# An expert-choice MoE kernel: a column-sorted copy of x for the gather, and merged routing operations

## The chip, the cores and the metric

One Trainium2 chip, one core. The metric is the device time of one execution in microseconds; of the kernel before there are three runs. TensorE, VectorE (DVE), ScalarE (ACT), GpSimd (POOL) and the DMA engines run side by side and meet at semaphores. All arithmetic that this text speaks of is float32.

## The reference

Two blocks of two layers each, on x of 256 tokens by 1024 columns. The change lies in the second block, whose layers end in a mixture of experts in which each of 16 experts picks its own 32 tokens:

```python
def expert_choice_ffn(xn, w_router, w_gate, w_up, w_down):
    B, S, D = xn.shape
    cap = EC_CAPACITY * S // N_EXPERTS                       # 2 * 256 // 16 = 32
    aff = jax.nn.softmax((xn @ w_router).astype(jnp.float32), axis=-1)
    g, idx = lax.top_k(aff.swapaxes(1, 2), cap)
    bidx = jnp.arange(B)[:, None, None]
    xs = xn[bidx, idx]
    hid = jax.nn.silu(jnp.einsum('becd,edf->becf', xs, w_gate)) * jnp.einsum('becd,edf->becf', xs, w_up)
    y = jnp.einsum('becf,efd->becd', hid, w_down) * g[..., None].astype(xn.dtype)
    return jnp.zeros_like(xn).at[bidx, idx].add(y)
...
for l in range(DEPTH):                                       # DEPTH = 2
    ...
    h = h + o @ w_out[l]
    h = h + expert_choice_ffn(rms_norm_2(h, ffn_norm[l]), w_router[l], w_gate[l], w_up[l], w_down[l])
return rms_norm_2(h, final_norm)
```

Gate, up and down are 1024 by 1024 for each expert: 12.6 MB an expert, 201 MB a layer, 403 MB in both, of some 614 MB that the kernel reads.

## The kernel before

**Engines and signals.** Every engine has its own program, written out in order; an engine waits with `e.wait_ge(*V("Pm0", l))` until VectorE (P is TensorE, A is ScalarE, G is GpSimd, D a DMA) has passed the step of that name. SyncE issues nearly all loads, in the fixed order of a list, and waits ahead of each until its place in memory is free; a load that waits holds up those behind it. PSUM has eight banks that TensorE takes in turn.

**Weight places.** A block is 512 rows of one matrix, 2.097 MB; an expert has two of gate, two of up and two of down. They go into a ring of five places and, in the expert phase, seven more that hold other things at first: `combine`, `dispatch`, `outputs`, `rest` and `late` are used once a layer, `more` and `hT` are used again like the ring. `first_blocks` says which of the first twelve blocks goes where, and in which order they are asked for. `rest` is made of four pieces, and SyncE waits for the last value product of the attention (`pv2` 7) ahead of it, as ahead of `dispatch` and `outputs`; ahead of `combine` it waits for `pv2` 4, ahead of `more` for the last transposed scores (`pT2` 15), ahead of `hT` for the router's last product.

**From x to the first product** (`z_turn`, `z_route`, `experts`). x stands in SBUF with tokens on the partitions, `x4[:, t, h, q, c]` with column 512h+4q+c of token tile t; the contraction runs over c as a separate index, so that a block's rows of one c are read with a step of four elements. TensorE transposes x (`tr`, line 709) and multiplies it with the router's weights. VectorE takes the maximum and subtracts it, ScalarE the exponential, VectorE sum, reciprocal and product (`aff`). TensorE transposes `aff` to experts by tokens, VectorE finds the 32 largest of each expert in four rounds of `max` and `match_replace`, which writes -1 over what it found, and marks them with `is_lt` 0 (`chosen`). TensorE turns the marks back (`sel`) and counts them with a triangular product (`slot`), so that each chosen token has its place 1 to 32. VectorE builds `Pm`: for each token, expert and place 1 where the token stands there, times the token's norm factor; `Pm0` is the part of the first four experts, then comes that of the other twelve. TensorE gathers with products of x by `Pm` (`gather`, eight column groups c, two token tiles, each float32 product two instruction rows): `xs0` holds four experts' tokens, in two halves of four groups; VectorE evacuates the first half, ScalarE the second, times the norm's gain (`fncol`). Then `gate_up(0)` multiplies: its first half reads the first half of `xs0` and two blocks of gate and up, which are let go behind it, its second half the others.

**Spare products.** `spare` puts products of the identity on TensorE in places where it waits; their results are never read. `SPARE` says how many in each of the two layers.

**The steady phase.** For each expert s: `gate_up(s)`, `down(s-1)`, `hidden(s)`, and the scatter of an earlier expert; behind s = 2 stand the gather for the other twelve experts and the building of the scatter matrices (`rest()` of each engine). At the layer's end VectorE adds the result to x (`x_out`, site "moe").

## Time and profile before

| | us |
|---|---|
| median of three runs | 2193.86 (2193.86 to 2196.22) |
| the profiled execution, whole time | 2191.11 |
| its span in the trace | 2189.7 |
| TensorE busy | 1883.1 (86%) |
| VectorE busy | 912.5 (42%) |
| ScalarE busy | 634.5 (29%) |

The page's second part shows the DMA engines' busy share as 9 of 9 tenths in two long runs of slices, some 1204 to 1587 us and 1806 to 2135 us. These lie in the expert phases of layer 0 and layer 1. TensorE's busy share is lower there than elsewhere, 6 or 7 tenths. A busy share of TensorE counts products at either level of its clock, so it doesn't say by itself how near the engine is to its limit.

To read it: find first which engine the others wait for in the long phases, then go to the stretches between them and follow the engines instruction by instruction.

### The profile page before, as it was taken

The numbers are of one execution on the slowest core, as the hardware profiler recorded it, in microseconds if no ns is written. First come the engines' busy times: TensorE is split into PE (matmuls) and PEld (weight loads), VectorE is DVE, ScalarE is ACT, GpSimd is POOL, SyncE is SP. The second block draws the span as 40 slices with busy tenths as digits, with TensorE's granted clock in tenths as the row PEclk, the third lists the DMA queues.
The fourth block names the chain that finished last, engine by engine and source line by source line (L and its number), as shares of the span: only waits on it lengthen the run. The fifth ranks groups of instructions, "written<-read, shape, count | busy, mean of one in ns | idle before, by whom it ended". The sixth has DMA issues, their size and how long they took to land.

```text
span 2189.7 us, 31044 instructions
## 1 busy us (share of the span) xinstructions
PE 1883.1 (86%) x12852; PEld 1254.5 (57%) x12852; DVE 912.5 (42%) x1536; ACT 634.5 (29%) x1098; POOL 43.2 (2%) x46
## 2 busy tenths in 40 slices
PE   6999999999999999999899766666798997666666
PEld 3887888987888889988655322112275652212212
DVE  3675576645576676646753100000068520000001
ACT  3244235535245235534441100000055310000001
POOL 0001000000002000000000000000000000000000
PEclk9999999999999999999999988788899998878788
DMA  9565348556533354554558999999983789999997
GB/s 335 217 231 193 117 154 309 192 192 233 190 138 133 120 187 156 193 192 82 220 215 350 429 426 427 427 426 428 419 270 120 307 366 425 428 426 426 427 427 325
DMA packets 119750, 617.50 MB, mean 282 GB/s; under 512 B 18448, under 2 KB 21434, under 8 KB 86586
## 3 DMA queue, kind: packets, MB, share of 16 engines
q1 hardware_dynamic: 119034, 613.85, 70.8%
q8 instruction: 103, 1.69, 0.3%
q10 hardware_dynamic: 576, 1.66, 0.2%
q14 instruction: 37, 0.30, 0.0%
HBM read 614.44 MB, written 1.05 MB: 281 GB/s over the span
## 4 chain that ended last, share of the span: by engine, by line
PE 60%; DMA 27%; DVE 8%; ACT 2%; issue 1%; SPq 0%; POOL 0%; DVEq 0%; ACTq 0%
PE pb L706 57%; DMA ring<-in_w_up_dram 18%; DMA ar<-in_w_up_dram 4%; DMA hT<-in_w_up_dram 3%; PE pb L709 2%; DVE ar L1640 2%; DVE ar L1648 2%; DMA ring<-in_w_down_dram 1%; DMA ring<-in_ada_w_dram 1%; DVE small L1656 1%; DVE ar L1644 1%; DVE ar L1652 1%; ACT ar L2442 1%; DVE small L1644 0%; ACT hp L2442 0%
## 5 line engine op out<-in xcount | busy, mean ns | idle before, releaser
L706 PE MATMUL pb<-ring,ar 128*32 128x512 f32 (+2 forms) x2144 | 407.0, 734 | 179.9 <-DMA ring<-in_w_up_dram 101.6
L706 PE MATMUL pb<-ar 64*64 64x64 f32 (+10 forms) x3752 | 460.9, 371 | 75.7 <-DMA ring<-in_w_up_dram 69.2
L2446 ACT COPY ar<-pb 128x512 f32<-128x512 f32 (+2 forms) x195 | 112.8, 579 | 916.5 <-PE pb L706 865.4
L1652 DVE COPY ar<-pb 128x512 f32<-128x512 f32 (+5 forms) x98 | 58.7, 599 | 734.2 <-PE pb L706 721.3
L706 PEld LDWEIGHTS pb<-ar 64*64 64x64 f32 (+5 forms) x3752 | 214.7, 144 | 241.7 <-issue 224.2
L706 PEld LDWEIGHTS pb<-ring,ar 128*32 128x32 f32 (+1 forms) x2144 | 105.5, 133 | 394.9 <-issue 385.7
L706 PE MATMUL pb<-hT,ring 128*128 128x256 f32 x1024 | 235.4, 386 | 0.4 <-ACT ar L2442 0.4
L706 PEld LDWEIGHTS pb<-hT,ring 128*128 128x128 f32 x1024 | 193.0, 192 | 33.6 <-issue 7.8
L1640 DVE TENSOR_TENSOR ws<-ring,ws 128x1024 fp32r<-128x1024 f32 x128 | 156.9, 1226 | 123.9 <-ACT ws L2446 122.1
L706 PE MATMUL pb<-hs,ws 128*128 128x256 f32 x1536 | 186.0, 283 | 3.7 <-ACT aux L2446 1.5
L706 PEld LDWEIGHTS pb<-hs,ws 128*128 128x128 f32 x1536 | 184.7, 192 | 5.6 <-ACT aux L2446 1.7
L706 PE MATMUL pb<-ws,h1s 128*128 128x512 f32 x768 | 175.8, 390 | 0.0
L2446 ACT CAST ws<-ring 128x1024 fp32r<-128x1024 f32 x128 | 134.2, 1048 | 127.3 <-PE pb L706 123.4
L706 PEld LDWEIGHTS pb<-ws,h1s 128*128 128x128 f32 x768 | 144.0, 188 | 30.8 <-issue 1.0
L706 PE MATMUL pb<-wp,hp 128*128 128x512 f32 (+1 forms) x636 | 140.0, 378 | 3.5 <-DVE wp L1640 1.6
L706 PEld LDWEIGHTS pb<-wp,hp 128*128 128x128 f32 x636 | 113.6, 188 | 28.6 <-DVE wp L1640 4.4
L709 PEld LDWEIGHTS pb<-c,ar 128*128 128x128 f32 (+3 forms) x620 | 73.3, 155 | 66.6 <-issue 39.2
L709 PE MATMUL pb<-c,ar 128*128 128x128 f32 (+3 forms) x620 | 92.9, 285 | 21.3 <-DMA c<-in_c_dram 9.2
L1640 DVE TENSOR_TENSOR wp<-ring,wp 128x1024 fp32r<-128x1024 f32 (+1 forms) x53 | 61.2, 1155 | 54.7 <-ACT wp L2446 53.2
L1648 DVE SCALAR_TENSOR_TENSOR ar<-ar,pb 128x256 f32<-128x256 f32 (+1 forms) x84 | 40.7, 485 | 66.4 <-ACT ar L2442 59.3
L2446 ACT CAST wp<-ring 128x1024 fp32r<-128x1024 f32 (+1 forms) x53 | 52.5, 991 | 53.8 <-PE pb L706 52.5
L706 PE MATMUL pb<-ring,hT 128*128 128x512 f32 x128 | 58.5, 600 | 0.3 <-DVE ar L1648 0.3
(168 smaller groups left out, 1648.0 us busy)
## 6 DMA issues: line engine op xcount, KB each, us to landing
ring<-in_w_down_dram SPq DMA_DIRECT2D x46, 2048.0 KB, 28.2
ring<-in_w_gate_dram SPq DMA_DIRECT2D x42, 2048.0 KB, 28.6
ring<-in_w_up_dram SPq DMA_DIRECT2D x42, 2048.0 KB, 23.4
ring<-in_w_mlp_dram SPq DMA_DIRECT2D x32, 2048.0 KB, 7.8
ring<-in_w_in_dram SPq DMA_DIRECT2D x27, 2048.0 KB, 9.2
ring<-in_ada_w_dram SPq DMA_DIRECT2D x24, 2048.0 KB, 7.9
ar<-in_w_gate_dram SPq DMA_DIRECT2D x12, 2048.0 KB, 27.8
ar<-in_w_up_dram SPq DMA_DIRECT2D x12, 2048.0 KB, 23.9
```

The lines of the kernel that those rows point to most:

```text
L706: return e.matmul(o, l, r, start=start, stop=stop)
L709: return e.transpose(o, i, ident[0:i.shape[0], 0:i.shape[0]])
L1640: return e.tensor_tensor(o, i0, i1, op)
L1644: return e.tensor_scalar(o, i, s1, s2, op0, op1)
L1648: return e.scalar_tensor_tensor(out=o, in0=i0, scalar=s, in1=i1, op0=op0, op1=op1)
L1652: return e.tensor_copy(o, i)
L1656: return e.tensor_reduce(o, i, AX.X, op)
L2442: return e.activation(o, i, fn, scale=scale, **kw)
L2446: return e.copy(o, i)
```

## The change

1. A copy of x, `xG`, with the columns of one c side by side, in ScalarE's order ahead of and behind the exponentials; the gather reads it instead of x. It stands where the first half of place `hT` was; `hT` now consists of the tile hT and of x itself, which is free once it is copied. `x_out` adds the result to the copy and writes x.
2. The second half of the gather (`first(1)`) stands behind the first half of `gate_up(0)`.
3. Routing: the maximum isn't subtracted; the exponential takes it as its bias, reads PSUM and returns the row sums. The marks aren't made; TensorE transposes the top-k's result and VectorE compares while it evacuates. `iota` counts from 1, so that one isn't subtracted. `Pm` is made for both token tiles at once, and the part of the twelve experts behind the evacuation of `xs0`. VectorE evacuates its half of `xs0` in one operation.
4. `rest` is asked for right behind `combine`, once the last scores are done (`s2` 15).
5. `SPARE`: one more ahead of `chosen`, two more ahead of `Pm0`, in both layers.

```diff
 SPARE = {
     ...
-    ("aff",): (2, 2), ("chosen",): (6, 6), ("Pm0",): (1, 1),
+    ("aff",): (2, 2), ("chosen",): (7, 7), ("Pm0",): (3, 3),
 }
...
-    two["iota"] = np.broadcast_to(np.arange(32), (128, 32))
+    two["iota"] = np.broadcast_to(np.arange(1, 33), (128, 32))
...
-                     more=[ar[:, 18432:22528]], hT=[ar[:, 22528:24576], hT[:, :]],
+                     more=[ar[:, 18432:22528]], hT=[hT[:, :], x[:, :]],
...
+        xG = v4(zone(22528, 2048), 2, 2, 4)
...
# TensorE, experts
-                    m = tr(pb[:, 16 * t:16 * t + 16], rt1_[:, 128 * t:128 * t + 128])
+                    m = tr(pb[:, 16 * t:16 * t + 16], rt0[:, 128 * t:128 * t + 128])
...
+                e.wait_ge(*A("x_apart", l, 3))
 
                 def gather(c, e0, n, pb, o):
                     for t in range(2):
-                        m = mm(pb[:, o:o + 32 * n], x4[:, t, c // 4, :, c % 4],
+                        m = mm(pb[:, o:o + 32 * n], xG[:, t, c // 4, c % 4, :],
                                Pm[:, t, e0:e0 + n].rearrange("p e s -> p (e s)"), t == 0, t == 1)
                     return m
-                for h in range(2):
+
+                def first(h):
                     k, pb = bank("xs0", l, h)
...
                     if x_ == 0:
+                        first(0)
                         e.wait_ge(*V("xs0", l, 0))
...
                         if (x_, h) == (0, 1):
+                            first(1)
                             e.wait_ge(*A("xs0", l, 1))
...
# VectorE, x_out
-                        tt(xs_, xs_, pb[:, :], ALU.add).then_inc(*V.up("x", site, l, n))
+                        apart = xG[:, t, h].rearrange("p c q -> p q c")
+                        tt(v4(xs_, 128), apart, v4(pb[:, :], 128), ALU.add).then_inc(*V.up("x", site, l, n))
...
# VectorE, experts
-                for t in range(2):
-                    m = ts(aff[:, t, :], ps("router", l, t)[:, 0:16], mx[:, t:t + 1], None, ALU.subtract)
-                    m.then_inc(*(V.up("logits", l) if t else step()))
+                stt(mx, mx, -1.0, rstd[:, :], ALU.mult, ALU.mult).then_inc(*V.up("logits", l))
                 e.wait_ge(*A("aff_e", l, 1))
-                reduce(smv, aff, ALU.add).then_inc(*step())
...
-                ts(rt1_, rt0, 0.0, None, ALU.is_lt).then_inc(*V.up("chosen", l))
                 e.wait_ge(*P("sel", l))
-                copy(sel, v4(ps("sel", l)[:, 0:32], 2)).then_inc(*V.up("sel", l))
+                ts(sel, v4(ps("sel", l)[:, 0:32], 2), 0.0, None, ALU.is_lt).then_inc(*V.up("sel", l))
...
-                ts(pm, pm, -1.0, None, ALU.add).then_inc(*step())
...
+                def selecting(e0, n, name):
+                    P4 = Pm[:, :, e0:e0 + n]
+                    tt(P4, bc(K2("iota").unsqueeze(1).unsqueeze(1), [128, 2, n, 32]),
+                       bc(pm3[:, :, e0:e0 + n].unsqueeze(3), [128, 2, n, 32]), ALU.is_equal).then_inc(*step())
+                    tt(P4, P4, bc(rstd[:, :].unsqueeze(2).unsqueeze(2), [128, 2, n, 32]), ALU.mult).then_inc(*V.up(name, l))
...
+                selecting(0, 4, "Pm0")
                 e.wait_ge(*P("xs0", l, 0))
-                for c in range(4):
-                    m = gathered(c, 0, 4, ps("xs0", l, 0)[:, 128 * c:128 * c + 128])
-                    m.then_inc(*(V.up("xs0", l, 0) if c == 3 else step()))
+                gathered(xs0, 0, 4, ps("xs0", l, 0)[:, :]).then_inc(*V.up("xs0", l, 0))
+                selecting(4, 12, "Pm")
...
# ScalarE
+            def x_apart(l, n):
+                t, h = n // 2, n % 2
+                act(xG[:, t, h], x4[:, t, h].rearrange("p q c -> p c q"), ACT.Copy).then_inc(*A.up("x_apart", l, n))
+
             def experts(l):
+                e.wait_ge(*P("stat", l, 7))
+                for n in range(3):
+                    e.wait_ge(*V("x", "out2", l, n))
+                    x_apart(l, n)
                 e.wait_ge(*V("logits", l))
                 for t in range(2):
-                    act(aff[:, t, :], aff[:, t, :], ACT.Exp, scale=rstd[:, t:t + 1]).then_inc(*A.up("aff_e", l, t))
...
+                    act(aff[:, t, :], ps("router", l, t)[:, 0:16], ACT.Exp, bias=S("r_mx", 2)[:, t:t + 1], scale=rstd[:, t:t + 1],
+                        accum=S("r_sm", 2)[:, t:t + 1]).then_inc(*A.up("aff_e", l, t))
+
+                e.wait_ge(*V("x", "out2", l, 3))
+                x_apart(l, 3)
...
# SyncE
+                    elif spot == "rest":
+                        e.wait_ge(*P("s2", l, 15))
...
                     elif spot == "hT":
                         e.wait_ge(*P("router", l))
+                        e.wait_ge(*A("x_apart", l, 3))
```

Of `first_blocks` the entry `("gu", 1, 3, "rest")` moves from behind `outputs` to behind `combine`.

TensorE in layer 0, from the spare products behind the router to the first gate/up product (c is the constants' tile, `pb<-c` a spare product, x and ar the gather's source, ring the weights). Before:

```order
L706 MATMUL pb<-c 128x256 x2
L709 MATMUL pb<-c,ar 16x128 x2
L706 MATMUL pb<-c 128x256 x6
L709 MATMUL pb<-c,ar 128x16 x2
L706 MATMUL pb<-ar 128x16
L706 MATMUL pb<-ar,c 128x16
L706 MATMUL pb<-ar 128x16
L706 MATMUL pb<-c 128x256
L706 MATMUL pb<-ar,x 128x128 x16
L706 MATMUL pb<-ring,ar 32x512 x18
```

And now:

```order
L707 MATMUL pb<-c 128x256 x2
L710 MATMUL pb<-c,ar 16x128 x2
L707 MATMUL pb<-c 128x256 x7
L710 MATMUL pb<-c,ar 128x16 x2
L707 MATMUL pb<-ar 128x16
L707 MATMUL pb<-ar,c 128x16
L707 MATMUL pb<-ar 128x16
L707 MATMUL pb<-c 128x256 x3
L707 MATMUL pb<-ar 128x128 x8
L707 MATMUL pb<-ring,ar 32x512 x16
L707 MATMUL pb<-ar 128x128 x8
L707 MATMUL pb<-ring,ar 32x512 x2
```

Three spare products are new, the gather's sixteen products read ar instead of x, and eight of them stand behind the sixteen of the first half product.

ScalarE in layer 0, from the second half of the transposed x (hT) to the first evacuations of the expert phase. Before:

```order
L2442 ACTIVATE ar,sq<-x 128x512 x2
L2442 ACTIVATE hT<-pb,small 128x256 x2
L2442 ACTIVATE ar<-ar,rstd 128x16 x2
L2442 ACTIVATE ar<-pb,small 128x128 x4
L2446 COPY ar<-pb 128x512
```

And now:

```order
L2444 ACTIVATE ar,sq<-x 128x512 x2
L2444 ACTIVATE hT<-pb,small 128x256 x2
L2444 ACTIVATE ar<-x 128x512 x3
L2444 ACTIVATE ar,small<-pb,small,rstd 128x16 x2
L2444 ACTIVATE ar<-x 128x512
L2444 ACTIVATE ar<-pb,small 128x128 x4
L2448 COPY ar<-pb 128x512
```

Three copies of a quarter of x stand ahead of the two exponentials, the fourth behind them.

SyncE in layer 0, the last of the twelve first loads and the first two behind them, with the semaphore that each waits for. Before:

```order
L3035 DMA ar<-in_w_gate_dram 128x4096 [waits pe_attn2]
L3035 DMA ar<-in_w_up_dram 128x4096 [waits pe_attn2]
L3035 DMA ar<-in_w_gate_dram 128x4096 [waits pe_attn2]
L3035 DMA ar<-in_w_up_dram 128x4096 [waits pe_attn2]
L3035 DMA ar<-in_w_up_dram 128x1024 [waits pe_attn2]
L3035 DMA ar<-in_w_up_dram 128x1024 x2
L3035 DMA c<-in_w_up_dram 128x1024
L3035 DMA ring<-in_w_down_dram 128x4096 [waits pe_acc] x2
L3035 DMA ar<-in_w_gate_dram 128x2048 [waits pe_route]
L3035 DMA hT<-in_w_gate_dram 128x2048
L3035 DMA ring<-in_w_gate_dram 128x4096 [waits pe_gu]
```

And now:

```order
L3052 DMA ar<-in_w_gate_dram 128x4096 [waits pe_attn2]
L3052 DMA ar<-in_w_up_dram 128x1024 [waits pe_attn2]
L3052 DMA ar<-in_w_up_dram 128x1024 x2
L3052 DMA c<-in_w_up_dram 128x1024
L3052 DMA ar<-in_w_up_dram 128x4096 [waits pe_attn2]
L3052 DMA ar<-in_w_gate_dram 128x4096 [waits pe_attn2]
L3052 DMA ar<-in_w_up_dram 128x4096 [waits pe_attn2]
L3052 DMA ring<-in_w_down_dram 128x4096 [waits pe_acc] x2
L3052 DMA hT<-in_w_gate_dram 128x2048 [waits act_route,pe_route]
L3052 DMA x<-in_w_gate_dram 128x2048
L3052 DMA ring<-in_w_gate_dram 128x4096 [waits pe_gu]
```

The four pieces of `rest` have moved up behind `combine`, and the last first load waits for ScalarE too.

## Rows read from the trace of the kernel before

**Rows 1.** Chain that ended last, in order of time: start us, us, what.

```profile
1235.93 25.61 DMA ar<-in_w_up_dram
```

**Rows 2.** Windows: each engine's busy us and instructions, TensorE clock, DMA share, GB/s.

```profile
core 0: us, PE busy (x) PEld busy (x) DVE busy (x) ACT busy (x) POOL busy (x), PEclk, DMA share, GB/s
...
1150.00:1152.00 2.00, 2.00 (x7) 1.64 (x6) 1.52 (x5) 0.00 (x0) 0.00 (x0) 0.50 1.00 418
1153.00:1159.00 6.00, 3.60 (x19) 2.62 (x18) 4.30 (x16) 0.00 (x0) 0.00 (x0) 1.00 0.97 411
...
1163.00:1169.50 6.50, 6.50 (x50) 3.95 (x52) 0.79 (x3) 1.47 (x4) 0.00 (x0) 1.00 0.00 0
...
1240.00:1580.00 340.00, 221.85 (x1260) 67.95 (x1260) 17.08 (x34) 17.71 (x34) 0.00 (x0) 0.82 1.01 427
...
1737.00:1743.00 6.00, 5.25 (x14) 4.02 (x14) 4.79 (x17) 0.06 (x1) 0.00 (x0) 0.50 1.02 430
```

**Rows 3.** Timeline of SyncE in layer 0: start us, us, what it issues.

```profile
1169.57 0.33 SPq L3035 DMA_DIRECT2D ring<-in_w_gate_dram  x1
...
1173.01 0.33 SPq L3035 DMA_DIRECT2D ring<-in_w_down_dram  x1
...
1196.02 0.33 SPq L3035 DMA_DIRECT2D ar<-in_w_gate_dram  x1
1218.73 0.33 SPq L3035 DMA_DIRECT2D ring<-in_w_up_dram  x1
```

**Rows 4.** Timeline of VectorE in layer 0, from the router on.

```profile
1147.85 0.51 DVE L1644 TENSOR_SCALAR ar<-pb,small 128x16 f32<-128x16 f32 x2
1149.07 0.19 DVE L1656 TENSOR_REDUCE small<-ar 128x2 f32<-128x32 f32 x1 [0.71 <-ACT ar L2442]
...
1154.66 0.28 DVE L1644 TENSOR_SCALAR ar<-ar 16x256 f32<-16x256 f32 x1
...
1156.67 0.18 DVE L1644 TENSOR_SCALAR small<-small 128x32 f32<-128x32 f32 x1
1156.89 0.62 DVE L1640 TENSOR_TENSOR ar<-ar,small 128x128 f32<-128x128 f32 x2
1157.54 0.61 DVE L1644 TENSOR_SCALAR ar<-ar,rstd 128x128 f32<-128x128 f32 x2
```

**Rows 5.** Timeline of ScalarE in layer 0, over the same stretch.

```profile
1142.87 0.63 ACT L2442 ACTIVATE ar<-x 128x512 f32<-128x512 f32 x1 [1.24 <-DVE x L1648]
1143.41 0.19 ACT L2442 ACTIVATION_READ_ACCUMULATOR ar<-x 128x1 f32 x1
1144.81 0.98 ACT L2442 ACTIVATE hT<-pb,small 128x256 f32<-128x256 f32 x2 [1.22 <-PE pb L709]
1148.39 0.65 ACT L2442 ACTIVATE ar<-ar,rstd 128x16 f32<-128x16 f32 x2 [2.60 <-DVE ar L1644]
1165.98 1.57 ACT L2442 ACTIVATE ar<-pb,small 128x128 f32<-128x128 f32 x4 [16.94 <-PE pb L706]
```

**Rows 6.** Groups by form over the whole span: xcount, busy us, mean ns, idle before.

```profile
L1640 DVE TENSOR_TENSOR x<-x,pb 128x512 f32<-128x512 f32 x8 | 5.5, 686 | 4.3 <-PE pb L706 4.3
...
L1640 DVE TENSOR_TENSOR ar<-ar,c 128x256 f32<-128x256 f32 x8 | 3.4, 424 | 0.3
...
L706 PEld LDWEIGHTS pb<-hT,ring 128*128 128x128 f32 x1024 | 193.0, 192 | 33.6 <-issue 7.8
...
L706 PEld LDWEIGHTS pb<-ar,x 128*128 128x128 f32 x128 | 34.7, 319 | 4.2 <-DVE ar L1644 3.3
```

**Rows 7.** Timeline of TensorE in layer 0: spare products, gather, gate/up product.

```profile
1150.13 4.01 PE L706 MATMUL pb<-c 128*128 128x256 f32 x12
...
1158.21 7.74 PE L706 MATMUL pb<-ar,x 128*128 128x128 f32 x32 [1.27 <-DVE ar L1644]
1165.87 4.06 PE L706 MATMUL pb<-ring,ar 128*32 128x512 f32 x34
```

**Rows 8.** Timeline of TensorE elsewhere: contiguous products in the first block; layer 1's spare products.

```profile
162.84 1.95 PE L706 MATMUL pb<-ar 128*128 128x128 f32 x16
...
1738.14 5.25 PE L706 MATMUL pb<-c 128*128 128x256 f32 x12
```

More of the change, by code:

```diff
@@ L89 @@
     "group": "stat g_sum xg",
-    "route": "router logits aff_e aff affT chosen sel slot Pm0 Pm xn xs0 xs1 PA PW",
+    "route": "router logits aff_e aff affT chosen sel slot Pm0 Pm xn xs0 xs1 PA PW x_apart",
     "norm": "root normed",
@@ L424, in program @@
         blocks, order = {}, []
-        first_blocks = (("gu", 0, 0, None), ("gu", 0, 1, None), ("gu", 0, 2, None), ("gu", 2, 1, "late"), ("gu", 1, 0, "combine"), ("gu", 1, 1, "more"),
-                        ("gu", 1, 2, "dispatch"), ("gu", 0, 3, "outputs"), ("gu", 1, 3, "rest"), ("down", 0, 0, None), ("down", 0, 1, None),
+        first_blocks = (("gu", 0, 0, None), ("gu", 0, 1, None), ("gu", 0, 2, None), ("gu", 2, 1, "late"), ("gu", 1, 0, "combine"), ("gu", 1, 3, "rest"), ("gu", 1, 1, "more"),
+                        ("gu", 1, 2, "dispatch"), ("gu", 0, 3, "outputs"), ("down", 0, 0, None), ("down", 0, 1, None),
                         ("gu", 2, 0, "hT"))
@@ L1492, in z_route @@
                     for t in range(2):
-                        psum.until(psum.at["router", l, t], V, "logits", l)
+                        psum.until(psum.at["router", l, t], A, "aff_e", l, t)
             def experts(l):
@@ L2340, in experts @@
                     own()
-                    e.match_replace(ws_[1 - r % 2], m8, ws_[r % 2], -1.0).then_inc(*step())
-                ts(rt1_, rt0, 0.0, None, ALU.is_lt).then_inc(*V.up("chosen", l))
+                    m = e.match_replace(ws_[1 - r % 2], m8, ws_[r % 2], -1.0)
+                    m.then_inc(*(V.up("chosen", l) if r == 3 else step()))
                 e.wait_ge(*P("sel", l))
-                copy(sel, v4(ps("sel", l)[:, 0:32], 2)).then_inc(*V.up("sel", l))
+                ts(sel, v4(ps("sel", l)[:, 0:32], 2), 0.0, None, ALU.is_lt).then_inc(*V.up("sel", l))
                 pm = S("pm", 32)
@@ L2348, in experts, with gathered @@
                 tt(pm3, v4(ps("slot", l)[:, 0:32], 2), sel, ALU.mult).then_inc(*V.up("slot", l))
-                ts(pm, pm, -1.0, None, ALU.add).then_inc(*step())
-                for e0, n, name in ((0, 4, "Pm0"), (4, 12, "Pm")):
-                    for t in range(2):
-                        m = tt(Pm[:, t, e0:e0 + n], bc(K2("iota").unsqueeze(1), [128, n, 32]),
-                               bc(pm3[:, t, e0:e0 + n].unsqueeze(2), [128, n, 32]), ALU.is_equal).then_inc(*step())
-                    for t in range(2):
-                        m = ts(Pm[:, t, e0:e0 + n], Pm[:, t, e0:e0 + n], rstd[:, t:t + 1], None, ALU.mult)
-                        m.then_inc(*(V.up(name, l) if t else step()))
-                def gathered(c, e0, n, src):
-                    return ts((xs1 if e0 else xs0)[:, c, :], src, fncol[l][:, c:c + 1], None, ALU.mult)
+                def selecting(e0, n, name):
[3 more added lines that the diff above has]
+                    tt(P4, P4, bc(rstd[:, :].unsqueeze(2).unsqueeze(2), [128, 2, n, 32]), ALU.mult).then_inc(*V.up(name, l))
+                def gathered(to, c0, nc, src):
+                    shape = [128, nc, to.shape[2]]
+                    return tt(to[:, c0:c0 + nc, :], v4(src, nc), bc(fncol[l][:, c0:c0 + nc].unsqueeze(2), shape), ALU.mult)
+                selecting(0, 4, "Pm0")
                 e.wait_ge(*P("xs0", l, 0))
-                for c in range(4):
-                    m = gathered(c, 0, 4, ps("xs0", l, 0)[:, 128 * c:128 * c + 128])
-                    m.then_inc(*(V.up("xs0", l, 0) if c == 3 else step()))
+                gathered(xs0, 0, 4, ps("xs0", l, 0)[:, :]).then_inc(*V.up("xs0", l, 0))
+                selecting(4, 12, "Pm")
                 def rest():
@@ L2375, in rest @@
                         e.wait_ge(*P("xs1", l, c))
-                        gathered(c, 4, 12, ps("xs1", l, c)[:, 0:384]).then_inc(*V.up("xs1", l, c))
+                        ts(xs1[:, c, :], ps("xs1", l, c)[:, 0:384], fncol[l][:, c:c + 1], None, ALU.mult).then_inc(*V.up("xs1", l, c))
                     for gp in range(0, 8, 2):
@@ L2913, in rest @@
                         e.wait_ge(*P("xs1", l, c))
-                        gathered(c, 4, 12, ps("xs1", l, c)[:, 0:384]).then_inc(*A.up("xs1", l, c))
+                        gathered(xs1[:, c, :], c, ps("xs1", l, c)[:, 0:384]).then_inc(*A.up("xs1", l, c))
                     for gp in range(1, 8, 2):
```

6 lines of the change are left out of this document (3 added, 3 removed).

## The prediction, made before the changed kernel was run

> **What bounds the kernel now.** I read the chain that ended last first. From the first expert of each second-block layer on, it alternates between a weight transfer that takes 23 to 26 us from issue to landing and a few us of products behind it [rows 1]: TensorE waits for weights. The windows say the same: from 1240 to 1580 us the DMA engines are fully busy at 427 GB/s and TensorE only for 222 of 340 us [rows 2]. So each expert phase is a stream of 2.097 MB blocks, 4.91 us each at that rate, and its end is set by its start. The stream has a hole: between 1163 and 1169.5 us the DMA share is 0.00 [rows 2]. All 12 places are full then, and the next load waits for the first half of the first gate/up product, which lets two ring places go at T = 1169.57 [rows 3]; layer 1 has an empty stretch of the same kind ahead of its own T. Behind T the stream never stops. Whatever moves T moves the end of the layer by as much, unless the stream runs dry later. The work between the router's last product and T is one chain through VectorE, ScalarE and TensorE.
>
> **The change part by part, layer 0.** All durations are from one execution of 2191.11 us.
>
> *Merged routing operations.* The two subtractions of the maximum, 0.51 us [rows 4], become one 128x2 operation; the nearest small one takes 0.18 (1156.67), so -0.33. The two exponentials, 0.65 [rows 5], now read PSUM, take the maximum as a second operand and return their sums. A returned sum ends 0.10 us after its ACTIVATE (1142.87+0.63 against 1143.41+0.19 [rows 5]), so +0.20 for two; the second operand isn't shown, and I take +0.3 in all (bounds +0.2 and +0.5). The sum over the row goes, 0.19 and 0.03 of hand-over: -0.22. The comparison behind the top-k goes: 0.28 and 0.03, -0.31 (it is done in the copy of `sel` instead, same size). The subtraction of one goes: 1156.67 to 1156.89, -0.22. The four operations for `Pm0`, 1156.89 to 1158.15, become two of 256 elements, 0.42 each [rows 6], with 0.03 between: 0.87 for 1.26, -0.39. Sum -1.2 us [rows 4].
>
> *The spare products.* TensorE is in order, so they can eat this. Those ahead of `chosen` go from 6 to 7 (12 to 14 rows), those ahead of `Pm0` from 1 to 3. In layer 0 the 12 rows ran from 1150.13 to 1154.14 [rows 7], at clock 0.50 first and 1.00 from 1153 on [rows 2]; two more at full clock cost 0.43, and they start 0.25 sooner: done at 1154.32, `chosen` at 1154.94-0.56=1154.38. Just hidden. The six rows ahead of `Pm0` take 1.3 us at full clock, about what VectorE takes there (0.19+0.03+0.87 and hand-overs): hidden. In layer 1 the 12 rows ran at 0.50 throughout (1737 to 1743 [rows 2]): 5.25 us [rows 8], 0.44 a row. Fourteen take 6.1 from 1737.9 on and end at 1744.0, where the twelve end at 1743.4: 0.6 late, which eats what is saved before and after it, and layer 1 keeps 0.0 of the 1.2.
>
> *The gather.* Now 32 rows of 128 columns begin at 1158.21 and the gate/up product at 1165.87 [rows 7]: 7.66 us, 0.24 a row. The loads of x, whose elements lie 16 bytes apart, take 0.319 us each, contiguous ones 0.192 [rows 6]; I take the load to set the row. The same shape from contiguous data: 16 rows in 1.95 us at full clock [rows 8]. With half of the gather behind the first half product, the way to that product is 1.95, 0.10 to VectorE (an estimate), one 512-element multiplication out of PSUM (0.69, as the x update [rows 6], in place of four of 128) and 0.06 back (1158.15 to 1158.21): 2.80 us. That is -4.86.
>
> By the Trainium skill (Advanced Engine Details and Errata, section SBUF Cachelines) accesses that each meet another 16-byte line pay a penalty, as those to x do; the two load rows agree in direction. By their ratio alone a row would fall to 0.24x0.192/0.319=0.145 us only, half a gather to 2.5, and the sum below would be 1.1 us smaller; the row of the same shape decides.
>
> *The copy of x.* Three copies of 512 elements stand on ScalarE ahead of the exponentials, one behind. ScalarE is idle from 1144.81+0.98=1145.79 to 1148.39 [rows 5]; at 0.63 each (the square of the same tile, 1142.87) they end at 1147.74, and the exponentials are wanted at 1148.06. Cost nothing, with 0.3 us of cover; what exceeds it lands on the chain. The strided read isn't in the trace: 0.63 if its step costs nothing, 0.63x0.319/0.192=1.05 if it costs what it costs a load; I take 0.63. The x update at the layer's end now reads the copy with a step of 512 bytes: 0.69 to 1.14 us, four a layer; I take 0.69.
>
> *The place released sooner.* `rest`, one block (4.91 us), is loaded behind the last scores instead of behind the last value product. The queue is past its fill before 1163 us even as it is [rows 2], and T will be later than that. It costs and brings nothing, but keeps the fill clear of T. The last block, asked for behind the fourth copy instead of behind the router, comes some 2 us later into a queue that is still full of earlier ones; hidden by the same 4.91 us.
>
> *Sum.* Layer 0: -1.2-4.86=-6.1, T at about 1163.5. Layer 1: 0.0-4.86=-4.9. Together -11.0.
>
> *Behind T.* The second half product now waits for 16 gather rows, ScalarE's four evacuations (1.57 [rows 5]) and hand-overs: it ends 7.1 us behind T instead of 3.44 (1173.01 [rows 3]), while two blocks last 9.8. Up to 1196.02 eleven blocks are asked for, 54.0 us of stream; the twelfth comes at 1218.73, T+49.2 [rows 3], 4.8 us in hand. TensorE will be 3.7 us later against T there, so 1.1 us stay. No gap, barely.
>
> **The rivals.**
> (a) *The load isn't the bound.* If a gather row keeps 0.24 us, half of it takes 4.05 and only the split counts: -1.2-2.76 and -2.76, together -6.7: 2187.2. Against it stands the 1.95 us row; for it, that row is from another part of the program.
> (b) *Strided reads cost VectorE and ScalarE as they cost the load.* Copies at 1.05 us end at 1148.99, 0.95 behind the exponentials' time; x updates cost up to 4x0.45=1.8. Two layers: 5.5, leaving 5.5: 2188.4. This is the same section's rule of the Trainium skill; no run here shows it on these engines.
> (c) *The stream runs dry* at the second half product or the twelfth block. Every us beyond the margins of 2.7 and 1.1 is lost: at 3 us more on that way, some 2 a layer, 2187.
> (d) *The clock drops in part*: low for one layer's gather or its first product costs 2 to 4 us: 2187.
> (e) *Slower: the low clock of layer 1's spares holds through the whole stretch.* Both levels are in the trace, 0.50 (1.2 GHz) and 1.00 (2.4), and the new waits for the two evacuations leave TensorE idle where it had none. Spares then cost 1.5 (layer 0) and 1.4 (`Pm0`, each layer) more, half a gather 2.1 (to the 0.24 a row of now), the half product (1165.87 to 1169.57) 3.7. Layer 0: -6.1+8.7=+2.6; layer 1: -4.9+7.2=+2.3; the second half product ends 12.9 us behind T, past the 9.8 of two blocks: 3.1 lost a layer. Together +11: 2205. It decides from some 5 us a layer on. Against it: before this change the clock was 1.00 from 1163 on [rows 2].
>
> **How the numbers follow.** The profiled execution, 2191.11 us, lies 2.75 below the median of the runs; I put the change on the median: 2193.86-11.0=2182.9, rounded to 2183. Chances: forecast 0.52, (a) 0.08, (b) 0.12, (c) 0.10, (d) 0.12, (e) 0.06. The range reaches from 2180, where both layers' spares are in time (-12.2) and some 1.5 us of the scatter that the three runs show, to 2190, which holds (a) to (d) but not their worst ends. A measurement can tell about 0.2%, 4.4 us, from no change: faster means below 2189.5. That holds for the forecast and most of (a) to (d): 0.82; their ends give 0.12 within, (e) 0.06 slower.
>
> **What would show it.** T some 6 us earlier in layer 0 and 5 in layer 1, against the router's last product; 16 gather rows in about 2 us, 0.12 a row; the DMA share 0 for a few us right ahead of T still (if it is not, the fill bounds T, and `rest` mattered); ScalarE's three copies done before the maximum; DMA share 1.0 from T to the end. The prediction is wrong if a gather row stays at 0.24 us, if the granted clock is 0.50 between `Pm0` and T, or if the DMA share drops behind T.

## The result, and the profile after

| | before | after |
|---|---|---|
| median of 13 runs each, us | 2193.86 (2191.65 to 2197.32) | 2189.55 (2186.49 to 2192.57) |
| ratio after / before | | 0.9977 (0.9970 to 0.9984) |
| the profiled execution, whole time / span, us | 2191.11 / 2189.7 | 2189.27 / 2188.0 |

Faster by 5.0 us going by the ratio (3.5 to 6.6), 4.3 by the medians. The forecast was 11.0 us, 2183.0. The sign came out, and the time lies inside the range, but more than half of the gain is missing.

The chain that ended last in the changed kernel (start us, us, what) has two guests that the chain of before had not: ScalarE's copies, and VectorE's x updates one right behind the other.

```profile
1148.23 1.12 ACT ar L2444
1149.44 1.14 ACT ar L2444
1150.66 1.12 ACT ar L2444
...
1236.15 24.36 DMA ar<-in_w_up_dram
...
1589.38 1.06 DVE x L1645
1590.53 1.06 DVE x L1645
1591.69 1.07 DVE x L1645
1592.85 1.04 DVE x L1645
```

Timeline of ScalarE in layer 0, which answers to [rows 5]:

```profile
1147.14 0.98 ACT L2444 ACTIVATE hT<-pb,small 128x256 f32<-128x256 f32 x2 [1.22 <-PE pb L710]
1148.23 3.54 ACT L2444 ACTIVATE ar<-x 128x512 f32<-128x512 f32 x3
1151.86 0.36 ACT L2444 ACTIVATE ar<-pb,small,rstd 128x16 f32<-128x16 f32 x1
1152.12 0.19 ACT L2444 ACTIVATION_READ_ACCUMULATOR ar<-pb,small,rstd 128x1 f32 x1
1152.35 0.36 ACT L2444 ACTIVATE ar<-pb,small,rstd 128x16 f32<-128x16 f32 x1
1152.61 0.19 ACT L2444 ACTIVATION_READ_ACCUMULATOR ar<-pb,small,rstd 128x1 f32 x1
1170.32 1.57 ACT L2444 ACTIVATE ar<-pb,small 128x128 f32<-128x128 f32 x4 [16.31 <-PE pb L707]
```

Timeline of VectorE over the same stretch, which answers to [rows 4]:

```profile
1149.77 0.39 DVE L1661 TENSOR_REDUCE small<-pb 128x1 f32<-128x16 f32 x2 [1.64 <-PE pb L707]
1150.19 0.16 DVE L1653 SCALAR_TENSOR_TENSOR small<-small,rstd 128x2 f32<-128x2 f32 x1
...
1157.78 0.40 DVE L2344 MATCH_REPLACE8 ar<-ar 16x256 f32<-16x256 f32 x1
...
1160.88 0.42 DVE L1645 TENSOR_TENSOR ar<-ar,small 128x256 f32<-128x256 f32 x1
1161.34 0.42 DVE L1645 TENSOR_TENSOR ar<-ar,rstd 128x256 f32<-128x256 f32 x1
1163.91 0.69 DVE L1645 TENSOR_TENSOR ar<-pb,small 128x512 f32<-128x512 f32 x1 [2.15 <-PE pb L707]
```

The maximum is ready at 1150.35, and ScalarE copies until 1151.77: the exponentials start 1.5 us late. Timeline of TensorE, which answers to [rows 7]:

```profile
1153.29 0.60 PE L710 MATMUL pb<-c,ar 128*16 128x128 f32 x2 [2.65 <-DVE ar L1645]
1153.67 5.60 PE L707 MATMUL pb<-c 128*128 128x256 f32 x14
1159.20 0.29 PE L710 MATMUL pb<-c,ar 16*128 16x16 f32 x2
...
1160.47 1.54 PE L707 MATMUL pb<-c 128*128 128x256 f32 x6
1161.85 2.02 PE L707 MATMUL pb<-ar 128*128 128x128 f32 x16
1164.66 3.64 PE L707 MATMUL pb<-ring,ar 128*32 128x512 f32 x32 [0.79 <-DVE ar L1645]
```

TensorE waits 2.65 us for `aff`, then the 14 spare rows take 5.60 us; the top-k ends at 1158.18, the transposes of its result start at 1159.20, another 1.0 us late. From the gather's start to the gate/up product it is 2.81 us. The windows show the clock in the spare products (0.56), the hole ahead of T and the stream behind it, as [rows 2]:

```profile
core 0: us, PE busy (x) PEld busy (x) DVE busy (x) ACT busy (x) POOL busy (x), PEclk, DMA share, GB/s
...
1153.67:1159.20 5.53, 5.53 (x15) 4.18 (x15) 3.98 (x13) 0.33 (x1) 0.00 (x0) 0.56 0.77 279
...
1161.00:1168.30 7.30, 6.51 (x54) 3.43 (x52) 3.34 (x5) 0.00 (x0) 0.00 (x0) 1.00 0.01 3
1168.30:1176.00 7.70, 5.62 (x48) 2.73 (x48) 0.00 (x0) 1.82 (x5) 0.00 (x0) 1.00 0.88 326
1240.00:1580.00 340.00, 222.29 (x1263) 68.20 (x1264) 17.56 (x34) 17.92 (x35) 0.00 (x0) 0.82 1.01 427
```

SyncE, as [rows 3]: T, the first load that the first half product lets go, and the load behind the second half product 7.28 us later (7.1 forecast).

```profile
1168.36 0.33 SPq L3052 DMA_DIRECT2D ring<-in_w_gate_dram  x1
...
1175.64 0.33 SPq L3052 DMA_DIRECT2D ring<-in_w_down_dram  x1
```

And the group by form of the x update, 0.69 us each in [rows 6]:

```profile
L1645 DVE TENSOR_TENSOR x<-ar,pb 128x512 f32<-128x512 f32 x8 | 8.4, 1044 | 4.9 <-PE pb L707 3.9 <-DVE x L1645 0.5
```

**Where the time went.** T alone misleads here, since the executions reach the router at different times. I cut each span at three events a layer: VectorE's first maximum (max), T, and the start of x_out. The differences of their starts, in us, add up to the span:

| | to max, L0 | max to T | T to x_out | to max, L1 | max to T | T to x_out | to the end |
|---|---|---|---|---|---|---|---|
| before | 1147.44 | 22.13 | 420.67 | 145.21 | 22.44 | 421.84 | 9.97 |
| after | 1149.77 | 18.59 | 421.02 | 147.13 | 18.76 | 421.13 | 11.60 |
| copies behind the squares | 1150.94 | 15.92 | 420.88 | 147.13 | 15.92 | 421.72 | 11.59 |
| and written back (second run) | 1148.44 | 16.14 | 420.80 | 145.87 | 15.92 | 421.26 | 10.27 |
| copies without steps | 1148.37 | 16.22 | 420.66 | 145.49 | 15.95 | 421.83 | 10.18 |

The forecast was 16.0 and 17.5 in the second and fifth columns and nothing elsewhere. The changed kernel gained 3.5 and 3.7 us there, lost 1.9 and 1.6 in the two stretches with x_out, lost 0.4 and gained 0.7 from T to x_out, and lost 2.3 ahead of the router. I take that last term for scatter: the fourteen executions traced here reach the maximum between 1147.44 and 1153.84 us, that of before first of all, and 170 us into the program, where all do the same, it is already 1.2 to 4.4 us ahead of the others (its execution lies 2.75 us below its median).

### The profile page after: what moved, and what is told of

Read it like the earlier page. It is cut to its first block, busy times and chain, and to the rows that moved or that the text cites. A ratio compares the mean times of both kernels' runs of the same rounds, so it can differ in the third digit from the quotient of the medians.

```text
span 2188.0 us, 31068 instructions
## 1 busy us (share of the span) xinstructions
PE 1880.1 (86%) x12864; PEld 1245.3 (57%) x12864; DVE 911.8 (42%) x1514; ACT 643.5 (29%) x1110; POOL 43.2 (2%) x46
## 3 DMA queue, kind: packets, MB, share of 16 engines
HBM read 614.44 MB, written 1.05 MB: 281 GB/s over the span
## 4 chain that ended last, share of the span: by engine, by line
PE 61%; DMA 27%; DVE 7%; ACT 3%; issue 1%; SPq 0%; POOL 0%; DVEq 0%; ACTq 0%
PE pb L707 58%; DMA ring<-in_w_up_dram 17%; DMA ar<-in_w_up_dram 4%; PE pb L710 3%; DMA x<-in_w_up_dram 2%; DMA ring<-in_w_down_dram 2%; DVE ar L1653 2%; DVE ar L1645 1%; ACT ar L2444 1%; DMA ring<-in_ada_w_dram 1%; DVE small L1661 1%; DVE ar L1649 1%; DVE x L1645 1%; DVE ar L1657 0%; ACT ar L2448 0%
## 5 line engine op out<-in xcount | busy, mean ns | idle before, releaser
L707 PE MATMUL pb<-ar 64*64 64x64 f32 (+10 forms) x3680 | 424.1, 348 | 32.7 <-DMA ring<-in_w_up_dram 26.3
L1657 DVE COPY ar<-pb 128x512 f32<-128x512 f32 (+3 forms) x96 | 58.3, 608 | 723.6 <-PE pb L707 713.8
L707 PEld LDWEIGHTS pb<-ar 64*64 64x64 f32 (+5 forms) x3680 | 221.8, 147 | 185.1 <-issue 159.6
L707 PE MATMUL pb<-hT,ar 128*32 128x512 f32 x200 | 67.4, 808 | 33.5 <-DMA ring<-in_w_up_dram 33.5
```

Of the source, the lines that this page charges most:

```text
L707: return e.matmul(o, l, r, start=start, stop=stop)
L1657: return e.tensor_copy(o, i)
```

## The experiments

My theory from the trace: steps in SBUF cost ScalarE and VectorE about what rival (b) feared, and the wait that they make brings TensorE's low clock into the spare products. Rivals: the spare products are too many whatever the copies do; the late second half product starves the stream; the place `rest`; the place of the copies and not their steps. All ratios are to the kernel before, with 95% intervals.

**1. Copies behind the squares.** ScalarE waits for each x update; each copy now stands behind the square of the same quarter.

```diff
             def z_sq(l, h):
+                if h == 0:
+                    e.wait_ge(*P("stat", l, 7))
                 for t in range(2):
                     square("out2", l, t, h, sqr_out2)
+                    x_apart(l, 2 * t + h)
...
             def experts(l):
-                e.wait_ge(*P("stat", l, 7))
-                for n in range(3):
-                    e.wait_ge(*V("x", "out2", l, n))
-                    x_apart(l, n)
                 e.wait_ge(*V("logits", l))
...
-                e.wait_ge(*V("x", "out2", l, 3))
-                x_apart(l, 3)
```

> Each copy of a quarter of x stands right behind the square of that quarter, where ScalarE waits for the next x update; none stands between the router and the exponentials. Theory (the strided copies at 1.12 us each delay the exponentials by 1.5 us a layer): exponentials start 0.05 us behind the maximum, the first load behind the first half product comes 17.1 us behind the maximum in place of 18.6 (layer 0), and the time falls by 3.0 us against the changed kernel, to about 2186.5. Rival (the spare products ahead of the top-k's end set that end): they start 1.5 us earlier but run longer at clock 0.50, 14 rows of 0.43 us, so that a layer gains 1.1 us or less: 2187.5 or more.

2185.03 us, ratio 0.9958 (0.9945 to 0.9970). ScalarE's timeline in layer 0, where the last copy now ends 3.3 us ahead of the exponentials:

```profile
1147.13 1.15 ACT L2444 ACTIVATE ar<-x 128x512 f32<-128x512 f32 x1
1148.38 0.98 ACT L2444 ACTIVATE hT<-pb,small 128x256 f32<-128x256 f32 x2
1151.55 0.36 ACT L2444 ACTIVATE ar<-pb,small,rstd 128x16 f32<-128x16 f32 x1 [2.19 <-DVE small L1653]
```

TensorE's shows what came with it, a wait of 1.17 us in place of 2.65 and faster spare products:

```profile
1152.97 0.39 PE L710 MATMUL pb<-c,ar 128*16 128x128 f32 x2 [1.17 <-DVE ar L1645]
1153.20 3.19 PE L707 MATMUL pb<-c 128*128 128x256 f32 x14
1157.70 0.29 PE L710 MATMUL pb<-c,ar 16*128 16x16 f32 x2 [1.31 <-DVE ar L2344]
```

The exponentials came 0.61 us behind the start of the first maximum in place of 2.09, 1.48 gained. T gained 2.67 and 2.84: the 14 spare rows ran in 3.19 us, full clock, and were done before the top-k. So in the trace of the changed kernel the copies had cost twice, once by themselves, once by TensorE's clock; how much of the second is there on average is the question of experiment 3.

**2. Ten spare rows in place of 14**, in the changed kernel.

```diff
-    ("aff",): (2, 2), ("chosen",): (7, 7), ("Pm0",): (3, 3),
+    ("aff",): (2, 2), ("chosen",): (5, 5), ("Pm0",): (3, 3),
```

> Five spare products (10 rows) ahead of the top-k's end in place of seven (14 rows). Theory (14 rows at half clock outlast the top-k by 1.0 us in layer 0 and 1.2 in layer 1): 10 rows of 0.43 us are 4.3 us and end before the top-k, which takes 4.5; the transposes behind it come 1.0 and 1.2 us earlier, the time falls by 2.2 us to about 2187.3, and the clock from the Pm0 operations on is 1.00 as before. Rival (the spares are what raises the clock): with fewer of them it is still 0.50 at the six rows ahead of Pm0 (2.6 us in place of 1.5) and at the gather (0.24 us a row or more in place of 0.126), which costs 1.1 to 3 us a layer: 2190 to 2194.

2190.42 us, 0.9987 (0.9978 to 0.9995). The transposes came 0.97 and 1.13 us earlier as the theory has it. In layer 1 the rival took it back; TensorE there, the six spare rows and the half gather:

```profile
1746.36 2.32 PE L707 MATMUL pb<-c 128*128 128x256 f32 x6
1748.47 2.87 PE L707 MATMUL pb<-ar 128*128 128x128 f32 x16
```

They take 1.54 and 2.02 at full clock. T came 17.68 (layer 0) and 19.20 us (layer 1) behind the maximum. The time did not fall by the 2.2 us of the theory, and the ratio differs from the changed kernel's by no more than the intervals allow. Fewer spare products do not mend it.

**3. No idle wait ahead of the transposes of `aff`**: copies as they are, but spare products where TensorE waited.

```diff
-    ("aff",): (2, 2),
+    ("aff",): (7, 7),
```

> The changed kernel with seven spare products (14 rows) in place of two ahead of the transposes of aff, where TensorE waits for the delayed exponentials; copies as they are. Theory (the exponentials' delay leaves TensorE idle for 2.65 us, the granted clock falls to 0.50, and the 14 rows behind run at half speed): without that idle time these 14 rows take 3.2 us in place of 5.6, the transposes of the top-k's result come 8.3 us behind the maximum in place of 9.4 and 9.6, and the time falls by some 2.4 us to 2187.1; the exponentials stay 2.1 us behind the maximum. Rival (the clock there has nothing to do with the wait): the 14 rows take 5.5 us as before and the time stays or rises.

2189.28 us, 0.9977 (0.9967 to 0.9986). TensorE in layer 0 (layer 1 shows the same lengths):

```profile
1150.71 3.27 PE L707 MATMUL pb<-c 128*128 128x256 f32 x14
1154.51 0.39 PE L710 MATMUL pb<-c,ar 128*16 128x128 f32 x2 [0.53 <-DVE ar L1645]
1154.73 3.19 PE L707 MATMUL pb<-c 128*128 128x256 f32 x14
```

In the trace the theory holds: 3.19 us in place of 5.60, the exponentials still 2.1 us behind the maximum, T 17.43 in both layers, 1.51 above experiment 1, which is the copies' delay alone. The median does not show the 2.4 us. The spare rows of kernels with the 2.65 us wait differ between executions (below): against 17.43, T comes 0.2 to 1.3 us later in the four layers traced with this order (the changed kernel and experiment 6). The trace of the changed kernel, slow in both layers, may be a bad one; how much the clock costs it on average stays open, between nothing and 1.4 us a layer (2.84 less 1.48).

**4. No split**: both halves of the gather ahead of the first half product, in the changed kernel and in that of experiment 1.

```diff
                     if x_ == 0:
                         first(0)
+                        first(1)
                         e.wait_ge(*V("xs0", l, 0))
...
                         if (x_, h) == (0, 1):
-                            first(1)
                             e.wait_ge(*A("xs0", l, 1))
```

> The second half of the gather stands ahead of the first half product again; everything else as in the changed kernel. Theory (each half of 16 rows is 2.05 us on the way to the first load): that load comes 2.05 us later in both layers, the time rises by 4.1 us to 2193.6; the second half product ends some 3.6 us behind that load in place of 7.3. Rival (the late second half product costs the stream part of what the split gains): the time rises by 2 us or less, to 2191.5 or lower, though the load comes 2.05 us later.

2190.75 us, 0.9986 (0.9977 to 0.9995). Both were off. From the transposes of the top-k's result to T it took 10.09 us against 9.16: the split is worth 0.93, not 2.05, because without it the second half's rows run while VectorE evacuates the first. The spare rows ahead of it happened to be shorter (4.39 and 4.78 us), so T stood where it was. Without the copies' delay:

> The kernel with the copies behind the squares, and both halves of the gather ahead of the first half product. Theory (without the split the second half's 2.05 us cover VectorE's evacuation of the first, so the split is worth 0.93 us a layer, not 2.05): the load comes 16.85 us behind the maximum in place of 15.92, the second half product ends 3.4 us behind it, the ratio rises by 0.0009 to 0.9967. Rival (the stream loses by the late second half product what the split gains): a ratio of 0.9958 or lower.

2184.75 us, 0.9960 (0.9947 to 0.9972), between the two expectations. Layer 1 shows the 16.86. Layer 0 had the low clock once more, at another place; TensorE, six spare rows and 32 gather rows (1.54 and 3.81 at full clock):

```profile
1156.50 2.91 PE L707 MATMUL pb<-c 128*128 128x256 f32 x6
1159.20 5.21 PE L707 MATMUL pb<-ar 128*128 128x128 f32 x32
```

**5. No copy of x**: the gather reads x with its step, x_out adds in place, `hT` is the old place.

```diff
-                        m = mm(pb[:, o:o + 32 * n], xG[:, t, c // 4, c % 4, :],
+                        m = mm(pb[:, o:o + 32 * n], x4[:, t, c // 4, :, c % 4],
...
-                     more=[ar[:, 18432:22528]], hT=[hT[:, :], x[:, :]],
+                     more=[ar[:, 18432:22528]], hT=[ar[:, 22528:24576], hT[:, :]],
...
-                        apart = xG[:, t, h].rearrange("p c q -> p q c")
-                        tt(v4(xs_, 128), apart, v4(pb[:, :], 128), ALU.add).then_inc(*V.up("x", site, l, n))
+                        tt(xs_, xs_, pb[:, :], ALU.add).then_inc(*V.up("x", site, l, n))
```

> No copy of x: the gather reads x with its step of 16 bytes, x_out adds to x in place, the place hT is as before the change; split, routing and the other parts stay. Theory (the copy costs 1.5 us a layer ahead of the exponentials and 1.25 to 1.55 at the layer's end, and brings 2.0 us, 16 rows at 0.24 against 0.126 us): the load behind the first half product comes 0.5 us later, the layer's end 0.9 us earlier, two layers: -1.8, about 2187.7, so the copy as built was a small loss. Rival (the copy is worth its whole 2.0 us a layer, its costs being hidden elsewhere): +4 us, 2193.5.

2192.38 us, 0.9992 (0.9983 to 1.0001): slower than the changed kernel by 2.8 us, 3.3 going by the ratios, where the rival had 4. TensorE's timeline in layer 0, the first half of the gather:

```profile
1162.81 3.97 PE L707 MATMUL pb<-ar,x 128*128 128x128 f32 x16
```

SyncE's, T and the load behind the second half product:

```profile
1171.27 0.33 SPq L3039 DMA_DIRECT2D ring<-in_w_gate_dram  x1
...
1182.19 0.33 SPq L3039 DMA_DIRECT2D ring<-in_w_down_dram  x1
```

16 rows take 3.97 us from x, 2.02 from the copy, as forecast. What my theory left out: the second half waits for such a gather too. Its load comes 10.92 (layer 0) and 9.23 us (layer 1) behind T where two blocks last 9.8. The twelfth block comes 56.65 and 54.96 us behind T where eleven last 54.0 (52.9 in the changed kernel). From T to x_out it is 425.01 and 423.06 us in place of 421. In layer 0 a part of this is not the gather: behind the wait for ScalarE's evacuations the second half product began at the low clock, and 1.7 us lie between its 10.92 and the 9.23 of layer 1, where the clock was 1.00. The windows show that clock, then the stream behind the late load of layer 0 (358 GB/s, 431 in the same window of the changed kernel) and about the twelfth block of layer 1 (352, against 421 at the same distance from T):

```profile
1178.00:1180.00 2.00, 2.00 (x12) 0.39 (x8) 0.00 (x0) 0.00 (x0) 0.00 (x0) 0.50 0.98 418
1184.00:1190.00 6.00, 6.00 (x64) 1.81 (x60) 0.84 (x2) 0.01 (x1) 0.00 (x0) 1.00 0.92 358
...
1813.00:1819.00 6.00, 6.00 (x51) 1.87 (x43) 0.00 (x0) 0.59 (x1) 0.00 (x0) 1.00 0.95 352
```

Here the stream loses, as in rival (c): in layer 0 at both places that it names, with the clock of rival (d) in it, and in layer 1 mainly at the twelfth block. The copy brings more than the 2 us a layer of its gather rows: it keeps both loads within the stream's margins.

**6. `rest` behind `outputs` again**, in the changed kernel.

```diff
-    ("gu", 1, 0, "combine"), ("gu", 1, 3, "rest"), ("gu", 1, 1, "more"),
+    ("gu", 1, 0, "combine"), ("gu", 1, 1, "more"),
...
-    ("gu", 0, 3, "outputs"), ("down", 0, 0, None),
+    ("gu", 0, 3, "outputs"), ("gu", 1, 3, "rest"), ("down", 0, 0, None),
...
-                    elif spot == "rest":
-                        e.wait_ge(*P("s2", l, 15))
```

> The place rest is asked for behind outputs and the last value product again; everything else as in the changed kernel. Theory (all twelve first blocks are in SBUF some microseconds before the first half product ends, in either order): the load behind that product keeps its distance of 18.6 us to the maximum, the DMA share is still 0 for some microseconds ahead of it, and the time stays at 2189.5. Rival (an early block brings its own 4.9 us a layer): the fill reaches up to the first half product and the time rises by 2 us or more.

2189.79 us, 0.9979 (0.9970 to 0.9988): nothing, as forecast. The window ahead of T (1171.18 here) holds more of the fill, and still a hole of 4.7 us, 0.52 of 9:

```profile
core 0: us, PE busy (x) PEld busy (x) DVE busy (x) ACT busy (x) POOL busy (x), PEclk, DMA share, GB/s
1162.00:1171.00 9.00, 7.90 (x62) 4.72 (x62) 3.84 (x7) 0.00 (x0) 0.00 (x0) 1.00 0.48 202
```

**7. The other order of the steps**, on top of experiment 1: the copy reads in x's order and writes with a step, x_out reads the copy in its order.

```diff
-                act(xG[:, t, h], x4[:, t, h].rearrange("p q c -> p c q"), ACT.Copy).then_inc(*A.up("x_apart", l, n))
+                act(xG[:, t, h].rearrange("p c q -> p q c"), x4[:, t, h], ACT.Copy).then_inc(*A.up("x_apart", l, n))
...
-                        apart = xG[:, t, h].rearrange("p c q -> p q c")
-                        tt(v4(xs_, 128), apart, v4(pb[:, :], 128), ALU.add).then_inc(*V.up("x", site, l, n))
+                        tt(x4[:, t, h].rearrange("p q c -> p c q"), xG[:, t, h], v4(pb[:, :], 128).rearrange("p q c -> p c q"), ALU.add).then_inc(*V.up("x", site, l, n))
```

> As the kernel with the copies behind the squares, but each copy reads x contiguously and writes with a step of 512 bytes, and x_out goes through the sorted order: it reads the copy contiguously, PSUM and x (written) with a step of 16 bytes. Theory (a strided read costs, a strided write does not): ScalarE's copies fall from 1.12 to about 0.63 us, x_out's quarters from 1.07 to 0.69, and the time falls by up to 2.8 us against that kernel, to a ratio of 0.9945. Rival (every strided access costs alike): copies stay at 1.1, x_out at 1.1 or more, the ratio at 0.9958 or above.

2186.22 us, 0.9957 (0.9944 to 0.9971), the ratio of experiment 1. Copies took 1.09 to 1.15 us, the x update 1.08 by its group by form:

```profile
L1645 DVE TENSOR_TENSOR x<-ar,pb 128x512 f32<-128x512 f32 x8 | 8.6, 1078 | 4.0 <-PE pb L707 3.0 <-DVE x L1645 0.5
```

The rival holds: on ScalarE a step on the side that is written costs as much as one on the side that is read.

**8. The copy without its steps**: x copied in its own order, where the copies stood in the changed kernel; the gather then takes wrong columns, and nothing else is left out.

```diff
-                act(xG[:, t, h], x4[:, t, h].rearrange("p q c -> p c q"), ACT.Copy).then_inc(*A.up("x_apart", l, n))
+                act(xG[:, t, h].rearrange("p c q -> p (c q)"), x3[:, t, 512 * h:512 * h + 512], ACT.Copy).then_inc(*A.up("x_apart", l, n))
...
-                        apart = xG[:, t, h].rearrange("p c q -> p q c")
-                        tt(v4(xs_, 128), apart, v4(pb[:, :], 128), ALU.add).then_inc(*V.up("x", site, l, n))
+                        tt(xs_, xG[:, t, h].rearrange("p c q -> p (c q)"), pb[:, :], ALU.add).then_inc(*V.up("x", site, l, n))
```

> The changed kernel with a copy of x that keeps x's order: the copies on ScalarE stand where they stood, but read contiguously; the gather reads the copy as if it were sorted, so it gathers wrong columns, and x_out reads it contiguously. All counts and sizes are those of the changed kernel; only the steps of the copy and of x_out are gone. Theory (the steps alone ate the gain): copies of 0.63 us end before the maximum, exponentials 0.6 us behind it, the load behind the first half product 15.9 us behind it in both layers, x_out's quarters 0.69 us; the time is that of the forecast, 2182 to 2183, a ratio of 0.995. Rival (the copies' place, not their step, delays the exponentials): the distance stays above 17.5 us and the ratio above 0.9965.

2180.08 us, 0.9938 (0.9925 to 0.9950). ScalarE in layer 0, where the maximum came at 1148.37:

```profile
1146.83 2.07 ACT L2443 ACTIVATE ar<-x 128x512 f32<-128x512 f32 x3
1149.00 0.36 ACT L2443 ACTIVATE ar<-pb,small,rstd 128x16 f32<-128x16 f32 x1
```

Three copies in 2.07 us, exponentials 0.63 us behind the maximum. This is the kernel that the forecast had costed, with the same instructions in the same places. By its ratio it gains 13.6 us (10.9 to 16.4) where the forecast had 11.0. The steps, those of the copies and of the x update, ate the gain, and not the copies' place.

**9. The copy written back**, on top of experiment 1: in the middle of the expert phase ScalarE is busy for 5% of the time; it puts the copy back into x's order there, so that x_out reads contiguously.

```diff
+        xH = v4(zone(1024, 2048), 2, 2)
...
+                    if 8 <= s < 12:
+                        act(v4(xH[:, (s - 8) // 2, s % 2], 128), xG[:, (s - 8) // 2, s % 2].rearrange("p c q -> p q c"),
+                            ACT.Copy).then_inc(*A.up("x_back", l, s - 8))
...
-                        apart = xG[:, t, h].rearrange("p c q -> p q c")
-                        tt(v4(xs_, 128), apart, v4(pb[:, :], 128), ALU.add).then_inc(*V.up("x", site, l, n))
+                        e.wait_ge(*A("x_back", l, n))
+                        tt(xs_, xH[:, t, h], pb[:, :], ALU.add).then_inc(*V.up("x", site, l, n))
```

> As the kernel with the copies behind the squares, and ScalarE writes the sorted copy back into x's order in the middle of the expert phase (four copies in a part of SBUF that is free there), so that x_out reads contiguous columns. Theory (x_out's strided reads lie on the path at the layer's end): x_out takes 0.69 us a quarter in place of 1.07, its stretch 3.3 us in place of 4.5 (layer 0) and 4.8 (layer 1); the time falls by 2.8 us against that kernel, from a ratio of 0.9958 to 0.9945, about 2182. Rival (the end is paced by TensorE's last scatter or by the next stage's weights): less than 1 us.

2184.84 us, 0.9956 (0.9943 to 0.9968). The stretches with x_out were 2.1 and 1.3 us shorter in the trace, but the median hardly below that of experiment 1, so both ran again on one chip:

> The kernel with the copies behind the squares once more, beside the next one on the same chip: ratio 0.9958 as before, the load 15.9 us behind the maximum in both layers.

> The kernel that also writes the sorted copy back, beside the one before. By the stages of its trace (x_out and what follows it 2.1 and 1.3 us shorter) it should be 2.5 to 3.4 us faster than that: a ratio of 0.9945. Rival (something else takes that back, as the first medians, 2185.0 and 2184.8, would have it): the two differ by less than 1 us.

2183.60 us, 0.9954 (0.9941 to 0.9968), and 2181.16 us, 0.9941 (0.9928 to 0.9953): 2.4 us between them, as the traces say, if five runs of each can tell. In the second run of experiment 1 layer 0 had the low clock in its spare products, and T 17.33 us behind the maximum there. The x update in the group by form:

```profile
L1646 DVE TENSOR_TENSOR x<-ar,pb 128x512 f32<-128x512 f32 x8 | 5.5, 688 | 5.3 <-PE pb L708 5.0
```

This last kernel beats both of the start: ratios of 0.9956 and 0.9941 against 0.9977 for the changed kernel.

## Why the prediction missed, step by step

- **The copy of x** is the step that failed. It was put "at 0.63 each" and at "Cost nothing, with 0.3 us of cover": three copies take 1.12 to 1.14 each, the exponentials start 1.5 us late, and the whole of it lands on the chain, 3.0 us in two layers. The bound was there (1.05, from the loads' ratio), and I took the other end, though the row that I had with that step, the load of x, said otherwise. The Trainium skill (Advanced Engine Details and Errata, section SBUF Cachelines) lets accesses that each meet another 16-byte line pay a penalty; the runs agree on ScalarE (1.12 against 0.63) and on VectorE (1.04 against 0.69).
- **The x update** is the same mistake: "0.69 to 1.14 us ...; I take 0.69" measured 1.04, and its stretches grew by 1.9 and 1.6 us. In layer 0 the four updates, from the start of the first to the end of the last, went from 3.26 to 4.51 us: 1.25, less than 4 x 0.35, since TensorE had spaced them 0.86 apart before. The rest lies behind them, and some of it is scatter: up to the next maximum the five executions without a step took 145.0 to 145.9 us, the nine with one 146.2 to 147.3. Rival (b) had the right mechanism; that its 2188.4 lies within 1.2 us of the median is in part luck, since it priced the copies' delay at 0.95 us a layer (1.48 measured), had nothing for the clock in the spare products, and took both from a gain of 11.0 us where 12.7 were there.
- **The spare products.** "Just hidden" in layer 0 held only at the clock of the trace of before. With the longer wait the 14 rows outlast the top-k by 1.0 us there and 1.1 in layer 1 (what experiment 2 gave back). For layer 1 I had 0.6 late and nothing left of the routing; in the first trace without the copies' delay (experiment 1) there is no such loss, and layer 1 gains 6.5 us; in other executions the low clock was there all the same (below).
- **The merged routing** held: from the maximum to the transposes of the top-k's result 6.76 us in experiment 1 against 7.55 before, -0.8 where I had -0.56 up to there (the exponentials with their sums take 0.94 us, +0.29 against my +0.3); the `Pm0` operations are two of 0.42.
- **Gather, split and evacuation** held as a sum, 2.81 us for 2.80. From those transposes to T experiment 1 takes 9.16 us against 14.58 before, -5.42 where the sum has -5.47. Its parts are the copy's 32 rows in 3.81 in place of 7.66, and only 0.93 from the split. Rival (a) is out.
- **`rest`** is worth nothing, as said; the last first load came 4.4 us later against the maximum, not some 2, and was hidden too (DMA share 0.01 ahead of T). **The stream** did not run dry in the changed kernel (T to x_out 421.0 and 421.1 us against 420.7 and 421.8 before; the twelfth block came 52.9 us behind T, the forecast 49.2 and 3.7), so rival (c) is out there; experiment 5 shows where it begins. The clock did fall, but only in the spare products, where rival (e) had it begin: it was 1.00 again from 1161 us on (1748 in layer 1), so that neither the gather nor the half product of rivals (d) and (e) ran at the low level.

The sum, put together again: T by -12.7 in two layers (experiment 1), +3.0 for the copies, +3.5 for x_out's stretches and 0 to +2.5 for the clock in the spare products gives -3.7 to -6.2; -5.0 was measured. The terms are those of single traces. Without its costs the change gained 1.7 us more than the 11.0 of the forecast, which hid a part of what the steps cost.

## What to carry to other kernels

When a change moves a step from one operand to another, whoever takes the step up can pay for it, as ScalarE and VectorE did here; cost it at the price of the nearest row that has such a step, on whatever engine, and give it cover of that size or a stretch in which the engine waits anyway. Cost an order of work from its events and not from the whole: cut the span at the same few events in each kernel, and scatter ahead of the change drops out. A wait put into an in-order engine can cost more than its length where that engine's clock falls behind it (up to 1.4 us a layer in these traces).

## What the runs showed of the hardware

- A copy of 512 float32 elements on each partition took ScalarE 0.63 us contiguous, 1.11 to 1.18 with a step of 16 bytes on the reading side and 1.09 to 1.15 with one of 512 bytes on the writing side. VectorE's addition of that size out of PSUM took 0.69 and 1.04 (a step of 512 bytes in one operand).
- TensorE's low clock (0.50, 1.2 GHz) came in some executions and not in others at the same place of the program. Behind a wait of 2.65 us the 14 spare rows never ran at full clock throughout (4.39 to 5.77 us in the six layers traced); behind one of 1.17 to 1.20 they took 3.19 us in eleven layers and 4.37 to 5.82 in five; with the wait filled, 3.19 in both. The kernel before had it without any copies: behind 1.44 us its 12 rows took 4.01 and 5.25 us. Where it comes in late, as in layer 0 of the second kernel of experiment 4, the low clock reaches into the gather and costs 3.2 us.
